# 91 more of the first gathered tile's rows summed before the last stage of a PEER trunk

### What is the reference?

```python
def peer(x, w_q, keys, u_tab, v_tab):
    ...
    ids = (e1 * N_KEYS + e2).reshape(nb, PEER_BLOCK, PEER_HEADS * PEER_TOPK)
    gw = jax.nn.softmax(vs, axis=-1).reshape(nb, PEER_BLOCK, PEER_HEADS * PEER_TOPK)
    xb = xt.reshape(nb, PEER_BLOCK, D)

    def blk(args):
        xi, ii, gi = args
        act = jax.nn.gelu(jnp.einsum('tkd,td->tk', u_tab[ii], xi, preferred_element_type=jnp.float32))
        return jnp.einsum('tk,tkd->td', (gi * act).astype(x.dtype), v_tab[ii])
...
    x = x + g2 * peer(h2, P['w_peer_q'], P['peer_keys'], P['peer_u'], P['peer_v'])
...
y_prompt = rms_norm(xp, g_final)
```

### Which lines change?

The list of rows per unit (`dots_in`) is new: 233 rows, not 142, are used ahead of the last stage. All 128 dot products of the first gathered tile are done before unit 120 (not 129), partly in earlier query units, and 105 of its 128 additions follow in units 120 to 143 (not 14). Six of the eight picks of the next gathered tile move from units 132 to 142 and 128 to 130 into units 113 to 118; two stay in units 128 and 130. The running sum of the first gathered tile goes into `x1g`, a part of the buffer that held the mixer's states, and no longer into `acc`; so it doesn't wait for the last store from `acc`. The tile's residual is read into `acc`, ahead of two loads of the second table, and the next gathered tile's input is read at unit 124 and not in the last stage.

```diff
     pick_slot = ([40, 42, 44, 46, 48, 50, 52, 53] + [54, 55, 56, 57, 59, 60, 61, 62] + [63, 65, 66, 67, 68, 69, 70, 71]
-                 + [88, 90, 92, 94, 96, 98, 99, 100] + [101, 102, 104, 105, 106, 108, 109, 110] + [128 + 2 * h for h in range(PH)])
+                 + [88, 90, 92, 94, 96, 98, 99, 100] + [101, 102, 104, 105, 106, 108, 109, 110] + [113, 114, 115, 116, 117, 118, 128, 130])
...
-    dots_in = {**{s: 4 for s in range(72, 78)}, 78: 2, 79: 2, 81: 3, 82: 5, **{s: 4 for s in range(83, 88)},
-               **{s: 3 for s in range(89, 98, 2)}, 103: 5, 107: 5, **{s: 6 for s in range(111, 118)}, 118: 5,
-               **{s: 2 for s in range(131, 144, 2)}}
+    dots_in = {**{s: 4 for s in range(72, 78)}, 78: 2, 79: 2, 81: 3, 82: 5, 83: 4, 84: 4, 85: 4, 86: 6, 87: 6, 88: 3,
+               **{s: 3 for s in range(89, 98, 2)}, 90: 5, 92: 6, 94: 6, 96: 6, 97: 4, 98: 4, 103: 5, 107: 5, 111: 6, 112: 6,
+               **{s: 5 for s in range(120, 124)}, **{s: 4 for s in range(124, 128)}, 128: 2, 129: 6, 130: 2,
+               **{s: 4 + s % 2 for s in range(131, 144)}}
...
-    weights_slot = 129
+    weights_slot = 120
...
+                if d == 124:
+                    sp.wait_ge(dots_done, 1)
+                    sp.wait_ge(st_h2[GATHER[1] % 2], 16 * (GATHER[1] // 2 + 1))
+                    sp.dma_start(h2g[:], T["h2"][GATHER[1]]).then_inc(h2g_in, 16)
...
             load_u(3)
+            sp.dma_start(gate2, T["mod"][0:1, 5 * D:6 * D].to_broadcast([P, D])).then_inc(end_in, 16)
+            sp.dma_start(gfin, T["g_final"].rearrange("(a d) -> a d", a=1).to_broadcast([P, D])).then_inc(end_in, 16)
+            sp.dma_start(acc[:], T["x1"][GATHER[0]]).then_inc(x1_in, 16)
             load_v(2)
             load_v(3)
-            loads = {step_of(ROWS * gi + PICKS) + 3: gi + 1 for gi in range(len(GATHER) - 1)}
+            loads = {step_of(ROWS * gi + PICKS) + 3: gi + 1 for gi in range(1, len(GATHER) - 1)}
...
-                if s == 3:
-                    sp.dma_start(gate2, T["mod"][0:1, 5 * D:6 * D].to_broadcast([P, D])).then_inc(end_in, 16)
-                    sp.dma_start(gfin, T["g_final"].rearrange("(a d) -> a d", a=1).to_broadcast([P, D])).then_inc(end_in, 16)
-                    sp.dma_start(x1g, T["x1"][GATHER[0]]).then_inc(x1_in, 16)
...
-                    sp.dma_start(y_of(GATHER[gi]), x1g).then_inc(stored, 16)
+                    sp.dma_start(y_of(GATHER[gi]), x1g if gi else acc[:]).then_inc(stored, 16)
...
             def add_row(n):
                 k = n % ROWS - PICKS
-                into = ps_row if n >= ROWS else acc[:]
+                into = ps_row if n >= ROWS else x1g
...
                 dve.wait_ge(used, ROWS * gi + PICKS)
-                if gi == 0:
-                    dve.wait_ge(st_x1[GT - 1], 16 * NG)
-                s_.link(nc.vector.memset(ps_row if gi else acc[:], 0.0))
+                s_.link(nc.vector.memset(ps_row if gi else x1g, 0.0))
...
-                    finish(gi, ps_row if gi else acc[:], acc[:], x1g)
+                    if gi == 0:
+                        finish(gi, x1g, x1g, acc[:])
+                    else:
+                        finish(gi, ps_row, acc[:], x1g)
```

### Where does the old version spend its time?

How to read it: one execution, slowest core, us unless ns; L and a number is a source line. 1 busy time by engine, 2 the same in 40 slices (tenths; PEclk the granted TensorE clock), 3 DMA queues, 4 the chain that set the end, 5 groups by cost and what they waited for, 6 DMA issues and landing times.

```text
span 4407.7 us, 41727 instructions
## 1 busy us (share of the span) xinstructions
PE 3987.0 (90%) x12950; PEld 2150.0 (49%) x12950; DVE 2952.2 (67%) x6584; ACT 1060.5 (24%) x2380; POOL 1527.8 (35%) x1524
## 2 busy tenths in 40 slices
PE   6999998799999988789886899999999999999993
PEld 1444446666655555556553444444444444444441
DVE  0111126733334987679576799999999989987788
ACT  0111113334411155567564011111111111111110
POOL 0000000100000014104214666666665666566563
PEclk8999998679999999799997999999999999999997
DMA  8111125522246349557567999999999999999996
GB/s 306 67 53 49 54 94 155 175 65 75 61 158 188 113 179 356 188 163 274 220 211 285 384 393 400 389 384 401 401 390 372 385 385 385 370 392 398 361 394 231
DMA packets 558252, 1134.97 MB, mean 257 GB/s; under 512 B 44364, under 2 KB 305996, under 8 KB 552928
## 3 DMA queue, kind: packets, MB, share of 16 engines
q0 software_dynamic: 187312, 680.61, 40.0%
q1 hardware_dynamic: 355768, 408.99, 27.5%
q10 hardware_dynamic: 14976, 43.00, 2.5%
HBM read 1048.12 MB, written 84.33 MB: 257 GB/s over the span
## 4 chain that ended last, share of the span: by engine, by line
PE 43%; DVE 19%; DMA 8%; issue 5%; ACT 2%; POOL 2%; SPq 0%; DVEq 0%; ACTq 0%; POOLq 0%
PE tl_ps L2063 12%; PE tl_ps L2079 11%; DVE tl_ps L2364 7%; PE tl_ps L1906 5%; DMA big<-in_peer_u 4%; PE tl_ps L1976 4%; PE tl_ps L1924 2%; DVE late L2356 2%; PE tl_ps L1949 2%; DMA late<-in_peer_u,ids 2%; PE tl_ps L2027 2%; PE tl_ps L2055 2%; POOL late L1807 1%; DMA s_sc<-tl_route_or_g 1%; PE tl_ps L1880 1%
## 5 line engine op out<-in xcount | busy, mean ns | idle before, releaser
L2079 PE MATMUL tl_ps<-big 128*128 128x512 f32 x2048 | 909.8, 598 | 22.7 <-POOL big L1819 16.6
L2063 PE MATMUL tl_ps<-big 128*128 128x512 f32 x2048 | 908.9, 597 | 0.0
L1807 POOL DMA_INDIRECT late<-in_peer_u,ids x538 | 551.9, 1026 | 875.8 <-DVE late L2356 701.6
L1807 POOL DMA_INDIRECT late<-in_peer_v,ids x516 | 512.4, 993 | 442.8 <-DVE tl_ps L2364 222.4
L2079 PEld LDWEIGHTS tl_ps<-big 128*128 128x128 f32 x2048 | 382.9, 192 | 461.2 <-issue 443.0
L2063 PEld LDWEIGHTS tl_ps<-big 128*128 128x128 f32 x2048 | 382.9, 192 | 434.6 <-issue 434.6
L2364 DVE SCALAR_TENSOR_TENSOR tl_ps<-late,big,tl_ps 128x1024 f32<-128x1024 f32 x410 | 527.8, 1287 | 36.9 <-DVE tl_ps L2364 0.9
L2356 DVE SCALAR_TENSOR_TENSOR late<-late,tl_ps 128x1024 f32<-128x1024 f32 x410 | 478.6, 1216 | 6.3 <-DMA late<-in_peer_u,ids 5.2
L1906 PE MATMUL tl_ps<-big 128*128 128x384 f32 x1152 | 398.6, 497 | 6.9 <-ACT tl_route_or_g L2142 4.6
L2263 ACT COPY big<-tl_ps 128x512 f32<-128x512 f32 x256 | 149.4, 584 | 902.7 <-PE tl_ps L2055 902.7
L387 PE MATMUL pj_ps_z<-big,late 128*128 128x512 f32 (+1 forms) x864 | 351.6, 567 | 8.8 <-DMA big<-in_w_in 8.1
(11 more groups left out here) (335 smaller groups left out, 4721.8 us busy)
## 6 DMA issues: line engine op xcount, KB each, us to landing
big<-in_peer_u SPq DMA_DIRECT2D x128, 512.0 KB, 7.3
big<-in_peer_v SPq DMA_DIRECT2D x128, 512.0 KB, 9.2
big<-in_w_merge SPq DMA_DIRECT2D x72, 512.0 KB, 4.0
s_g<-late ACTq DMA_DIRECT2D x32, 1024.0 KB, 6.3
tl_route_or_g<-s_g SPq DMA_DIRECT2D x32, 1024.0 KB, 27.4
big<-in_w_peer_q SPq DMA_DIRECT2D x48, 512.0 KB, 5.3
big<-in_w_branch SPq DMA_DIRECT2D x72, 256.0 KB, 4.3
late<-in_w_ada SPq DMA_DIRECT2D x8, 2048.0 KB, 7.8
```

The costliest lines, as they stand in the source:

```text
L1807: nc.gpsimd.indirect_dma_start(ring[slot_of[n]], None, table[0], bass.IndirectOffsetOnAxis(ap=keep.ids[:, at:at + 1], axis=0)).then_inc(ro ...
L2063: mm = nc.tensor.matmul(ps_a, utt[:, s % 2, k, :], h2t[:, k, :], start=(k == 0), stop=(k == DC - 1))
L2079: mm = nc.tensor.matmul(ps_o[v % 2][:, b, :], w[:, slot, i * P:(i + 1) * P], vch[:, slot, b * 512:(b + 1) * 512], start=(c == 0), stop=(c ...
```

### How long did it take before?

| | |
|---|---|
| median of 3 runs | 4396.49 us (4389.89 to 4403.5) |
| profiled execution, its own time | 4409.33 us |
| its span | 4407.7 us |
| TensorE matmul busy | 3987.0 us (90%) |
| VectorE busy | 2952.2 us (67%) |
| GpSimd busy | 1527.8 us (35%) |
| ScalarE busy | 1060.5 us (24%) |
| HBM traffic over the span | 257 GB/s mean |

### What was expected?

The prediction took TensorE, the DMA engines and VectorE as nearly full together in the last stage. A gain of 60 us there and a loss of 25 us in the units gave -35 us, so 4360 us, from 4318 to 4405.

### Did it help?

Change in run time: +0.35%.

The changed kernel takes 4418.84 us (median of 8 runs, 4403.74 to 4420.89) against 4400.85 us for the kernel before (8 runs): the ratio is 1.0035 with a 95% interval of 1.0022 to 1.0049. It is slower by about 0.35%, where 0.8% faster was forecast.

The account below looks back on a forecast made before the run.

Parts of the forecast that it names:

- That the last stage can only give back TensorE's waits: Last stage: TensorE's own work stays, so only its waits of 61.2, 16.6 and 6.1 us, 84 together, can be regained.
- the 117 us forecast: Last stage: taking out 91 row additions at 1.282 us each spares VectorE 117 us in all.
- The gain of 60 us: Last stage: 60 of TensorE's 84 us of waits gained, since two long table waits at its start and a rest stay.
- The cost of 25 us in the units: Output units and last query units, which take the moved rows: 25 us counted as lost there.
- the transfers come near to full: Last query units: with 69 rows, not 14, transfers nearly fill the DMA engines; part of the 25 us lost.
- almost no room over: Eight output units: 36 additions take VectorE 46 us in about 50 us, with the residual and norm right behind.
- The merge units and the query units of the middle group: About 35 dot products move from last merge units into earlier query units, six picks replace them; no cost counted.
- The way to the other side: Half of 117 us not hidden adds 58 us in the units, last stage returns 40: 4415 us; slower had chance 0.13.

### Why was the prediction wrong?

The change takes 91 row additions of the first gathered tile out of the last stage and puts them into the output and query units ahead of it. The kernel became 0.35% slower (4400.85 to 4418.84 us), because the units ahead of the last stage grew by 54 us in the profiled executions and the last stage shrank by only 44. The largest part is the last query units, which grew from 160.6 to 190.0 us; with the bytes of the moved rows cut and all additions kept they took 166.5 us. The prediction had put the units at 25 us and the last stage at 60.

- **That the last stage can only give back TensorE's waits: right for three quarters of it.** TensorE waited 61.2, 16.6 and 6.1 us there before, and 27.4, 19.5 and 3.5 us after; that is 33.5 us less. The rest of the 44.3 us is TensorE's own work, which the prediction took to stay as it was: the granted clock of the stage rose from 0.98 to 0.99, that is less time at 1.2 and more at 2.4 GHz. Its busy time over the stage, in windows of the kernel before and of the kernel after:

```profile
2358.00:4345.00 1987.00, 1895.85 (x5123) 886.98 (x5121) 1754.65 (x2892) 225.81 (x401) 1258.64 (x1278) 0.98 1.01 387
```

```profile
2416.00:4356.00 1940.00, 1885.06 (x5123) 884.72 (x5122) 1635.85 (x2802) 225.63 (x401) 1158.06 (x1187) 0.99 0.99 371
```

 With the same 5123 matmuls TensorE is busy for 10.8 us less. VectorE lost 119 us of work in the stage, about the 117 us forecast, and TensorE's waits for it fell by only 2.6 us. Which share the transfers had in the gain and which VectorE's time, no run separates.

- **The gain of 60 us: mis-sized, 44 measured.** With the 91 rows left out of the kernel before altogether, its units untouched, and the residual and the next tile's input read early as in the change, the stage fell by 41 us and the kernel to 4356.96 us (ratio 0.9913). So this is about what the rows were worth there, and it wasn't lost through where they went. The prediction took 60 of the 84 us of waits as gained, though it named two of the long ones, at the stage's start, as a reason to count less. Those two, from TensorE's timeline of the kernel before, are 38.5 us; without them 45 are left:

```profile
2400.14 1.12 PE L2055 MATMUL tl_ps<-ident,big 128*128 128x128 f32 x4 [19.48 <-DMA big<-in_peer_u]
...
2437.55 1.11 PE L2055 MATMUL tl_ps<-ident,big 128*128 128x128 f32 x4 [19.06 <-DMA big<-in_peer_u]
```

 The kernel after waits as long at the start of its last stage, 40.6 us, and all of the waits that it lost lie behind it:

```profile
2457.53 1.12 PE L2059 MATMUL tl_ps<-ident,big 128*128 128x128 f32 x4 [21.14 <-DMA big<-in_peer_u]
...
2471.41 0.66 PE L2059 MATMUL tl_ps<-ident,big 128*128 128x128 f32 x4 [3.53 <-DMA big<-in_peer_u]
...
2505.74 9.33 PE L2083 MATMUL tl_ps<-big 128*128 128x512 f32 x16 [15.91 <-POOL big L1823]
```

 In the changed kernel VectorE also finishes the first tile there and waits 18.0 us for its residual, which holds the gathers and GpSimd's weights behind it and then TensorE for the 15.9 us. That wait is no loss by itself: with the tile finished 40 rows later it went, waits for the first table grew by 19.0 us, and the kernel took 4418.76 us.

- **The cost of 25 us in the units: the step that failed; 54 us measured.** The prediction named the output and the last query units, listed VectorE's idle time and the mean DMA shares there, said of the query units only that "the transfers come near to full", and put 25 us on both together without working it out. In the last query units the transfers were the main price: +29.3 us. Windows of the output stretch and of the query stretch in the kernel before, then in the kernel after:

```profile
2128.00:2189.00 61.00, 48.90 (x165) 25.75 (x164) 19.38 (x32) 30.34 (x81) 4.35 (x3) 0.94 0.37 127
2198.00:2358.00 160.00, 131.76 (x575) 90.93 (x575) 107.08 (x392) 107.56 (x286) 23.13 (x16) 0.93 0.55 182
```

```profile
2143.00:2217.00 74.00, 51.28 (x161) 26.00 (x160) 65.81 (x73) 31.60 (x82) 47.56 (x39) 0.88 0.97 357
2226.00:2416.00 190.00, 142.67 (x575) 96.18 (x576) 125.13 (x176) 107.15 (x285) 89.60 (x72) 0.86 0.84 301
```

 Before, VectorE idled 53 us of the query stretch, and 55 additions need 71 us; but six picks left it too, and after it is busy for 125 of 190 us, so by its idle time the rows nearly fit. But the DMA share rose from 0.55 to 0.84, and it is a mean: in 27 of the 40 equal slices of this window the DMA engines are busy for nine tenths or more, where it was 10 of 40. Nearly all else that the stretch moves took longer to land. Three of its kinds of transfers, before and then after (KB each, median us from issue to landing):

```profile
big<-in_w_peer_q SPq DMA_DIRECT2D x11, 512.0 KB, 5.9
s_sc<-tl_route_or_g ACTq DMA_DIRECT2D x24, 128.0 KB, 1.7
big<-s_h2t SPq DMA_DIRECT2D x4, 512.0 KB, 9.3
```

```profile
big<-in_w_peer_q SPq DMA_DIRECT2D x11, 512.0 KB, 10.1
s_sc<-tl_route_or_g ACTq DMA_DIRECT2D x24, 128.0 KB, 6.4
big<-s_h2t SPq DMA_DIRECT2D x4, 512.0 KB, 26.7
```

 These are the waits that follow from it, in the kernel before, then in the kernel after, then in the run with few bytes, where each moved row brought only 8 of its 128 partitions (total us, times, longest us):

```profile
ACT tl_route_or_g L2142 <- DMA s_sc<-tl_route_or_g: 22.3, 10, 5.0
...
PE tl_ps L2027 <- ACT tl_hot_or_fin L2173: 6.0, 2, 3.6
```

```profile
ACT tl_route_or_g L2146 <- DMA s_sc<-tl_route_or_g: 38.1, 10, 6.6
...
PE tl_ps L2031 <- ACT tl_hot_or_fin L2177: 18.1, 5, 4.1
...
PE tl_ps L1980 <- DMA big<-in_w_peer_q: 9.9, 1, 9.9
```

```profile
ACT tl_route_or_g L2147 <- DMA s_sc<-tl_route_or_g: 24.6, 9, 5.5
...
PE tl_ps L2032 <- ACT tl_hot_or_fin L2178: 3.6, 1, 3.6
```

 ScalarE writes the scores out (`s_sc`) through two buffers, three tiles per head, so a copy waits until the store two before it has landed. ScalarE also makes half of the one-hot rows, in order behind that wait, so TensorE waits 18.1 us for it where it was 6.0; and TensorE waited 9.9 us once for query weights. With its idle times TensorE's clock fell too: the granted clock was 0.86 in place of 0.93, that is more time at 1.2 and not 2.4 GHz, and the same 575 matmuls were busy for 10.9 us longer. These three terms, of about the same size, make up the stretch's growth, less some small ones. Cutting the transfers of the rows in units 120 to 143 to 8 of 128 partitions, with all additions kept, took the first two away and brought the stretch from 190.0 to 166.5 us; keeping the transfers and cutting the additions to 64 of 1024 columns left it at 188.6. So the bytes of the rows are shown to be the cause of most of the growth: 23.5 of the 29.3 us, or some 18 against the 184.4 us that an equal stretch took in another run. Which of the delayed transfers counts for how much is read from the waits, not shown by a run. The additions aren't free either: with the 55 rows gone back into the last stage the stretch took 154.6 us, 12 less than with the bytes cut, and TensorE's waits for the one-hot rows that VectorE makes were 1.7 us, not 12.2. In the kernel before they were 10.3 us, with eight picks in VectorE's order where the change has two.

 The Trainium skill ("DMA: Bandwidth & Descriptors", section "Issuing engines are not separate DMA queues") says that transfers started by the scalar, sync or gpsimd engine run on the same 16 DMA engines and interleave. The trace agrees: with 55 more of GpSimd's gathers in the stretch ScalarE's stores took 6.4 us in place of 1.7, and 3.3 with the gathers' bytes cut.

- **The output units, "almost no room over": right.** They grew by 13.6 us, which with the query units' 29.3 is far over the 25 put on both. With the transfers cut the stretch took 73.0 us, with the additions cut 72.4, with both loads 74.9, and with the 36 rows put back into the last stage 61.7: additions (46 us, with the residual and norm behind them) and transfers fill it to nearly the same height.

- **The merge units and the query units of the middle group** were put at nothing. The merge units took 8.3 us more; six kernels with the new order of picks took 227.8 to 238.8 us there, the two with the old order 224.1 and 223.9. TensorE waited 22.6 us there for VectorE's one-hot rows, where it was 15.2. The middle query units, with 35 more dot products, took 184.1 to 188.2 us in those six, and 182.1 and 171.8 us in the other two: 2 to 16 us. No run isolates either cause.

- **The way to the other side came nearest.** It was put as 58 us added in the units and 40 given back, 4415 us; measured were 54 and 44, and 4418.84 us. Its mechanism was half right: the waits at the stage's start did stay, but it took the 58 us from VectorE's time, and in the query units it was mainly transfers that failed to hide. So the closeness of the 58 is in part luck.

Neither group of rows is to blame by itself: put back into the last stage, the 55 query rows made the kernel 4448.49 us and the 36 output rows 4423.09 us, both slower than the change. Returning rows costs the last stage more (61 and 22 us) than it spares the units (35 and 13). Yet all 91 together gave back only 44 us; so the stage's time is no straight line in the number of rows. With 1138 rows (the kernel before), 1102 and 1083 (the two with rows put back) and 1047 (the change) it took 1983, 1999, 1961 and 1938 us. Why the second stands so high stays open.

### What carries over to other kernels?

When work is moved into a stretch where an engine idles, price all that the work brings against that stretch: here each addition of 1.28 us brought 0.52 MB, and with these transfers small stores on the chain went from 1.7 to 6.4 us and one load of weights held TensorE for 9.9. A mean DMA share of 0.55 says little about the price: with 55 more rows in the last query units it rose to 0.84 and the stretch grew by 20 to 29 us, while with 35 more in the middle group's query units it rose from 0.68 to 0.94 and the stretch grew by 2 to 16, with the same stores there at 4.2 us before and 4.7 after. Which transfers the chain waits for has to be priced as well. In a stage where three engines are nearly full, ask how much the one that sets the end waits (84 us here), subtract the waits that the change leaves where they are (39 us at the start), and have a run that leaves the work out price it before it is placed.

### What did the runs show of the hardware that was not expected?

Either load alone filled the output stretch: 36 gathered rows with next to no additions, and 36 additions with next to no bytes, each took it from 61 to between 72 and 73 us, and both together to only 75. The DMA share in that stretch was 0.97 at 362 GB/s with the additions cut and 0.40 at 126 GB/s with the bytes cut, at nearly the same length.
